# A fused retention, gating and expert block on one core: the last projection block ordered by token tiles, only the last expert pair summed by products, and unread products around the first gather

## The diff under test

- The last block of w_out (steps 56 to 63) goes by token tiles: tile 0 through all eight steps, then tile 1, and so on. Its last four raw slices and low parts have memory of their own, so their loads wait for no slot. Transposes and logits of earlier tiles are put between the products, and VectorE routes each tile by itself.
- The loads of ring slots 1 to 3 are issued in one go behind the dense loads.
- Only pair 15 goes by products; 15 pairs are sent by indirect transfers.
- The last pair's gate and up weights come in two halves of the rows, and its products wait for each half. Adding back goes by token tiles, tiles 0 and 1 between the last pair's spreading and its low parts; the last sums, squares, scaling and store go by tiles too. The squares are of whole rows.
- TensorE does 8, 6 and 12 products of 128x512 whose results nobody reads, before the first row sums, before the second, and before the first transposes of gathered rows.

```diff
-SUMMED = NGROUP - 1
+KEEP_BUSY = (8, 6, 12)
+SUMMED = 1
+LATE = NSTEP - ND
+END = LATE + NT * ND
...
-        beside += [(58 + t, ("xT", t, 0)) for t in range(NT)]
-        beside += [(NSTEP - 1, ("logits", t, 0)) for t in range(2)]
-        beside += [(NSTEP, ("xT", t, 1)) for t in range(2)]
...
+        beside += [(LATE + 4 + 2 * t, ("xT", t, 0)) for t in range(NT)]
+        beside += [(LATE + 9, ("logits", 0, 0)), (LATE + 11, ("xT", 0, 1)),
+                   (LATE + 13, ("logits", 1, 0)), (LATE + 15, ("logits", 0, 1)),
+                   (LATE + 18, ("xT", 1, 1)), (LATE + 20, ("logits", 2, 0)),
+                   (LATE + 22, ("logits", 1, 1)), (LATE + 26, ("xT", 2, 1)),
+                   (LATE + 28, ("logits", 3, 0)), (LATE + 29, ("logits", 2, 1)),
+                   (END, ("xT", 3, 1)), (END, ("logits", 3, 1)), (END, ("ranks",))]
...
+            for slot in (1, 2, 3):
+                gate_up(slot, slot, s_wgu[slot // 2])
+                down(slot, slot, s_wd[slot // 2])
...
-            group(NGROUP - 1, LAST - GP)
+            sp.wait_ge(s_gu, NPAIR - GP)
+            for half in range(2):
+                for i in range(2):
+                    for m, w in ((0, w_gate), (1, w_up)):
+                        sp.dma_start(wgu[i][:, m, half_rows(half)], w[NE - 2 + i][:, half_rows(half)]
+                                     ).then_inc(s_wlast[half], 16)
...
             for t in range(NT):
+                residual(1, t)
+                if 0 < t < NT - 1:
+                    route(t - 1)
+                if t == NT - 1:
+                    route(NT - 2)
+                rstd(1, slice(t, t + 1), 1 + t + 1).then_inc(s_rstd, 1)
+            route(NT - 1)
...
                 spreading(P, s_spread)
+                add_back(0)
+                add_back(1)
                 for c in range(2):
...
-            add_back(0)
-            add_back(1)
-            dve.wait_ge(s_back, TOPK * NT)
-            add_pair(NGROUP - 1, LAST - 1, banks=last_sum_bank)
+            add_last(0)
+            add_last(1)
+            add_back(2)
+            add_last(2)
+            finished(0)
+            add_back(3)
+            add_last(3)
+            for t in range(1, NT):
+                finished(t)
...
+            for turn in range(LATE, END + 1):
+                if turn < END:
+                    t, k = divmod(turn - LATE, ND)
+                    step(LATE + k, (t,))
+                while todo and todo[0][0] == turn:
+                    do(todo.pop(0)[1])
...
+                def between(k):
+                    if last and k == 3:
+                        pe.wait_ge(s_wlast[1], 64)
...
+            def keep_busy(n):
+                for _ in range(n):
+                    pe.matmul(bk[4][:, :], ones, consth[:, H_NUMBER:H_NUMBER + S],
+                              start=True, stop=True)
+            keep_busy(KEEP_BUSY[0])
             pair_rows(0, 0)
+            keep_busy(KEEP_BUSY[1])
             pair_rows(0, 1)
+            keep_busy(KEEP_BUSY[2])
             pair_half(0, 0, 0)
             pair_half(0, 0, 1)
```

More of the change, by code:

```diff
@@ L233, in build @@
         gates = sb("gates", [P, TOPK, NT])
+        gain_row_at = at["next"]
         gain_row = sb("gain_row", [P, D])
@@ L275, in build @@
         w_raw = place("w_raw", [P, RAW, R], F32, arena)
+        raw_lo = place("raw_lo", [P, RAW, R], F32R, arena)
+        late_at = [spread_at, gain_row_at, gain_row_at + 2 * KiB, onehot_at]
+        late_raw = [place(f"late_raw{i}", [P, R], F32, late_at[i]) for i in range(RAW)]
+        late_lo = [place(f"late_lo{i}", [P, R], F32R, late_at[i]) for i in range(RAW)]
         w_hi = place("w_hi", [P, RAW, R], F32R, arena + 8 * KiB)
@@ L435, in build @@
         g_prep = sem("general_preparation_steps")
+        s_late = [sem(f"late_raw_loaded{i}") for i in range(RAW)]
+        g_ss = sem("general_squares_summed")
+        g_sd = sem("general_deviation_made")
+        g_rstd = sem("general_final_scale_made")
+        g_out = sem("general_rows_finished")
+        g_stored = sem("general_output_stored")
+        s_wlast = [sem(f"last_weights_loaded{half}") for half in range(2)]
         s_zero = sem("zero_tile_made")
@@ L568, in wait_down_read @@
             after(eng, s_y, r, 2, sent_before(r, q))
-            after(eng, s_ylo, r, 2, sums_before(r, q))
+            if sums_before(r, q):
+                eng.wait_ge(s_ylo, 2 * sums_before(r, q))
         def comes(r, q):
@@ L615, in wait_raw @@
                 eng.wait_ge(s_first[g - RAW], 16)
+            elif g >= LATE + RAW:
+                eng.wait_ge(s_late[g % RAW], 16)
             else:
@@ L619, in raw_loaded @@
         def raw_loaded(g):
+            if g >= LATE + RAW:
+                return s_late[g % RAW]
             return s_first[g - RAW] if RAW <= g < ND else s_raw[g % RAW]
@@ L666, in _ @@
                     down(0, 0, s_wd[0])
[L668 to L683, removed]
+            aux.wait_read(sp, ("mT", NT - 2, 0))
+            aux.wait_read(sp, ("mT", NT - 1, 0))
+            for slot in (1, 2, 3):
+                gate_up(slot, slot, s_wgu[slot // 2])
+                down(slot, slot, s_wd[slot // 2])
             main.wait_full(sp, (NB - 1, NT - 1))
@@ L711, in _ @@
                 group(r, GP)
-            group(NGROUP - 1, LAST - GP)
+            sp.wait_ge(s_gu, NPAIR - GP)
[4 more added lines that the diff above has]
+                                     ).then_inc(s_wlast[half], 16)
+            sp.wait_ge(s_down, 2 * (NPAIR - GP))
+            for i in range(2):
+                down(i, NE - 2 + i, s_wd[0])
             sp.wait_ge(s_down, 2 * (NPAIR - 2))
@@ L719, in _ @@
                     sp.dma_start(y_in[:, pick, t, :], y_rows[row:row + P, :]).then_inc(s_yin[t], 16)
-            sp.wait_ge(s_down, 2 * NPAIR)
+            for t in range(NT):
+                sp.wait_ge(s_out, t + 1)
+                sp.dma_start(out[0, tokens(t), :], outrow[:, t, :]).then_inc(s_stored, 16)
+            sp.wait_ge(s_stored, 16 * NT)
             with if_crowded(sp):
@@ L728, in _ @@
                     down(0, e, g_w)
[L729 to L732, removed]
+                for t in range(NT):
+                    sp.wait_ge(g_out, t + 1)
+                    sp.dma_start(out[0, tokens(t), :], outrow[:, t, :]).then_inc(g_stored, 16)
+                sp.wait_ge(g_stored, 16 * NT)
         @block.scalar
@@ L847, in _ @@
                         transposed_high("mT", mT_hi, t, 0)
[L848 to L858, removed]
+            act.activation(root_loaded[:], eps, ACT.Sqrt)
+            act.wait_ge(s_cleared, 16 * 2 * ND)
+            for t in range(NT):
+                main.wait_read(act, (NB - 2, t))
+                half_squares(t, 0)
                 read_aux(("xT", t, 0), xT[:, half_rows(0), tokens(t)])
@@ L905, in group @@
                     after(act, s_sent, r, 16, sent_before(r, q))
-                    after(act, s_sum, r, SUMS, sums_before(r, q))
+                    if sums_before(r, q):
+                        act.wait_ge(s_sum, SUMS * sums_before(r, q))
                     if by_sums(r, q):
@@ L912, in _ @@
             group_loop(act, group)
+            act.activation(root_again[:], eps, ACT.Sqrt)
+            for t in range(NT):
+                act.wait_ge(s_added, SUMS * (SUMMED - 1) + 2 * t + 2)
+                sum_squares(t, 2, xs[0][:])
+                act.wait_ge(s_ss, NT + t + 1)
+                deviation(2, slice(t, t + 1), stat[:, 6, t:t + 1], eps)
             with if_crowded(act):
@@ L923, in _ @@
                 act.wait_ge(g_added, SUMS * NE * NWIN)
[L926 to L936, removed]
+                for t in range(NT):
+                    if t:
+                        act.wait_ge(g_ss, t)
+                    act.activation(xs[0][:], x[:, t, :], ACT.Square, accum_out=stat[:, 6, t:t + 1]
+                                   ).then_inc(g_ss, 1)
+                act.wait_ge(g_ss, NT)
+                act.activation(stat[:, 7], stat[:, 6], ACT.Sqrt, scale=1.0 / D, bias=eps
+                               ).then_inc(g_sd, 1)
         @block.gpsimd
@@ L1188, in gate_tokens, with residual @@
                 ins.then_inc(aux.done(item), 1)
[L1190 to L1196, removed]
+            def residual(c, t):
+                item = (NB_IN + c, t)
+                main.wait_full(dve, item)
+                part = x[:, t, c * R:(c + 1) * R]
+                dve.tensor_tensor(part, main.bank(item)[:, :], part, ALU.add
+                                  ).then_inc(main.done(item), 1)
             for g in range(ND, NSTEP):
@@ L1250, in _ @@
                         transposed_low("mT", mT_hi, mT_lo, t, 0)
-                if g == 59:
-                    residual(0)
+            for t in range(NT):
+                residual(0, t)
             dve.wait_ge(s_hss, NT)
@@ L1256, in _, with route @@
                               ).then_inc(s_hbias, 1)
[L1257 to L1262, removed]
```

(131 more changed lines are left out.)

86 lines of the change are left out of this document (31 added, 55 removed).

## The computation

```python
h = rmsnorm(x, norm_mix_gain)                       # x: 512 tokens x 1024
proj = h @ w_in                                     # 1024 x 3072
ret = retention(q, k, v, gate, positions, ...)      # 4 heads of 128, chunks of 128
sgu = spatial_gating(gelu(u), gelu(vs), ...)        # chunks of 128
x = x + concatenate([ret, sgu]) @ w_out             # 1024 x 1024
t = rmsnorm(x, norm_ffn_gain)
# routing: the best of 4 groups, then the best 2 of its 8 experts for each token
for each of 32 experts e:                           # w_gate_up, w_up: 1024 x 256; w_down: 256 x 1024
    y += (silu(t @ w_gate_up[e]) * (t @ w_up[e]) * gates[:, e]) @ w_down[e]
out = rmsnorm(x + y, final_norm_gain)
```

## Baseline

| what | before |
|---|---|
| median of three runs | 517.98 us |
| the profiled execution: its own time, its span | 521.34 us, 519.5 us |
| PE, DVE, ACT busy | 451.1, 237.9, 143.7 us |
| data moved | 141.80 MB, mean 273 GB/s |
| mean granted TensorE clock | 0.938 |
| share of the chain that ended last: PE, SPq, DVE, DMA | 74, 8, 8, 7% |

### One profiled run, no edit

How to read it: one execution, slowest core, us unless ns; L and a number is a source line. 1 busy time by engine, 2 the same in 40 slices (tenths; PEclk the granted TensorE clock), 3 DMA queues, 4 the chain that set the end, 5 groups by cost and what they waited for, 6 DMA issues and landing times.

```text
span 519.5 us, 6524 instructions
## 1 busy us (share of the span) xinstructions
PE 451.1 (87%) x2246; PEld 284.2 (55%) x2246; DVE 237.9 (46%) x617; ACT 143.7 (28%) x244; POOL 81.8 (16%) x82
## 2 busy tenths in 40 slices
PE   4899999999999699992789999999999998787821
PEld 3688888888888588892333334433433433233320
DVE  3736838347845744127243245336434622011196
ACT  3464336344262532654001110111111010111014
POOL 1403535002500300011111020110110011100000
PEclk9899999999999899995579999999999999899975
DMA  8523398622122139954779999999999999997624
GB/s 312 176 67 98 101 375 266 204 89 62 62 81 81 40 112 399 380 219 187 285 303 375 413 422 417 417 419 419 419 417 420 421 419 420 417 419 291 237 95 162
DMA packets 33402, 141.80 MB, mean 273 GB/s; under 512 B 5809, under 2 KB 6081, under 8 KB 21088
## 3 DMA queue, kind: packets, MB, share of 16 engines
q1 hardware_dynamic: 28224, 132.13, 64.5%
q0 software_dynamic: 4720, 9.14, 5.1%
q10 hardware_dynamic: 432, 0.19, 0.1%
HBM read 134.04 MB, written 14.68 MB: 286 GB/s over the span
## 4 chain that ended last, share of the span: by engine, by line
PE 74%; SPq 8%; DVE 8%; DMA 7%; issue 2%; ACT 1%; DVEq 0%; POOLq 0%; ACTq 0%
PE ps_bank L1713 17%; PE ps_bank L1662 11%; PE ps_bank L1664 11%; PE ps_bank L1663 11%; PE ps_bank L1741 8%; DMA sb_wgu<-in_w_expert_up 5%; SPq L637 3%; PE ps_bank L1724 3%; PE ps_bank L1546 3%; PE ps_bank L1706 3%; SPq L644 2%; SPq L634 2%; PE ps_bank L1557 2%; PE ps_bank L1628 2%; DVE sb_x L1456 1%
## 5 line engine op out<-in xcount | busy, mean ns | idle before, releaser
L1713 PE MATMUL ps_bank<-sb_wgu,sb_xsT 128*64 128x512 f32 x512 | 123.4, 622 | 10.0 <-DMA sb_wgu<-in_w_expert_up 9.1
L1713 PEld LDWEIGHTS ps_bank<-sb_wgu,sb_xsT 128*64 128x64 f32 x512 | 38.7, 142 | 77.2 <-issue 76.9
L1662 PE MATMUL ps_bank<-sb_w_hi,sb_hT_hi 128*128 128x512 f32 x176 | 71.7, 407 | 2.2 <-DVE sb_w_lo L1072 2.2
L1664 PE MATMUL ps_bank<-sb_w_hi,sb_hT_lo 128*128 128x512 f32 x176 | 69.7, 396 | 0.0
L1663 PE MATMUL ps_bank<-sb_w_lo,sb_hT_hi 128*128 128x512 f32 x176 | 69.6, 396 | 0.0
L1741 PE MATMUL ps_bank<-sb_wd,sb_actT 128*64 128x512 f32 x256 | 60.3, 613 | 9.0 <-DVE sb_actT L1417 5.1
L1072 DVE SCALAR_TENSOR_TENSOR sb_w_lo<-sb_w_raw,sb_gmix,sb_w_hi 128x512 fp32r<-128x512 f32 x44 | 38.2, 887 | 50.8 <-ACT sb_w_hi L770 50.7
L1411 DVE TENSOR_TENSOR sb_acts<-sb_silu_g,ps_bank 128x256 f32<-128x256 f32 x16 | 6.7, 421 | 117.4 <-ACT sb_silu_g L883 117.4
L770 ACT ACTIVATE sb_w_hi<-sb_w_raw,sb_gmix 128x512 fp32r<-128x512 f32 x44 | 31.4, 721 | 64.4 <-PE ps_bank L1664 38.5
L883 ACT ACTIVATE sb_silu_g<-ps_bank 128x256 f32<-128x256 f32 x16 | 6.2, 385 | 143.0 <-PE ps_bank L1713 143.0
L1007 POOL DMA_INDIRECT sb_xs<-hx_rows,sb_row_of x16 | 16.3, 1018 | 160.3 <-DVE sb_row_of L1347 141.8
(11 more groups left out here) (194 smaller groups left out, 584.8 us busy)
## 6 DMA issues: line engine op xcount, KB each, us to landing
sb_wgu<-in_w_expert_gate_up SPq DMA_DIRECT2D x32, 1024.0 KB, 16.1
sb_wgu<-in_w_expert_up SPq DMA_DIRECT2D x32, 1024.0 KB, 18.9
sb_wd<-in_w_expert_down SPq DMA_DIRECT2D x32, 1024.0 KB, 21.3
sb_w_raw<-in_w_in SPq DMA_DIRECT2D x44, 256.0 KB, 3.1
y_rows<-sb_wide SPq DMA_DIRECT2D x16, 256.0 KB, 4.1
sb_w_raw<-in_w_out SPq DMA_DIRECT2D x16, 256.0 KB, 2.7
sb_y_in<-y_rows SPq DMA_DIRECT2D x8, 512.0 KB, 7.2
sb_x<-in_x SPq DMA_DIRECT2D x4, 512.0 KB, 6.0
```

The costliest lines, as they stand in the source:

```text
L1662: pe.matmul(dst, high[:, k, tokens(t)], w_hi_of(g), start=first, stop=False)
L1664: ins = pe.matmul(dst, low[:, k, tokens(t)], w_hi_of(g), start=False, stop=last)
L1713: ins = pe.matmul(gate_up_bank[half, :], xsT[:, k, half], wgu[slot][:, :, k, :], start=(k == 0), stop=(k == ND - 1))
```

## A guess before measuring

Serial chains were taken to bound both ends and transfers at 420 GB/s the middle. 4.4 - 1.9 + 5.5 = 8.0 us off 518 gave 510 us, range 504.5 to 515.5 us.

## Measured

The kernel now needs 1.6% more time.

The changed kernel took 527.05 us (median of four runs, 526.81 to 528.67), the kernel before 518.32 us (four runs, 516.53 to 520.48) beside it: a ratio of 1.0156, with a 95% interval of 1.0113 to 1.0198. It is slower, where I had forecast 510 us. The profiled executions have spans of 525.0 and 519.5 us, 5.5 us apart. That execution of the kernel before took 521.34 us, longer than any of its four timed runs, so the traces show less of a difference than the medians do.

The account below looks back on a forecast made before the run.

Parts of the forecast that it names:

- The end of the last block moves later by about as much as the work behind it shrinks.: Dense end to first pair: logits and transposes of three tiles join the last block, leaving routing of one tile behind it.
- The scaled rows still queue behind slot 4; the gather begins about 1 us earlier.: Before the first pair: scaled rows wait behind slot 4, also issued later; the 4.47 us gather begins about 1 us earlier.
- The unread products bring the first gate and up products to full clock, 2.4 us less.: First pair: unread products raise the clock beforehand, so gate and up products take about 7.0 us instead of 9.40.
- Refills that start earlier are kept in a stretch that transfers bound.: After the first pair: refills start earlier by the time gained, and this is kept, 4.4 us in all.
- Three more sends cost 1.9 us, and taking three sums off TensorE gives nothing.: Middle, limited by transfers: 0.8 MB more sent at 420 GB/s costs 1.9 us; less TensorE work gains nothing.
- The last weights in halves bring 4.4 us.: End: the last pair does half of its 8.78 us of products before the last half of its weights lands.
- Adding back earlier is worth 1.1 us.: End: half of 9.16 us of adding back moves ahead of the sums; waiting for rows leaves 1.1 us counted.
- 3.4 us for the first stretch: Dense part to first gate and up products: gather about 1 us earlier and products 2.4 us shorter.
- 1 us for what follows: Behind the first gate and up products: the raised clock saves perhaps 1 us more.
- -1.9 for the middle: First refills to last weights, transfers full at 420 GB/s: three more pairs sent lose 1.9 us.
- 5.5 for the end: Serial chain behind the last weights: 4.4 us from weights in halves and 1.1 us from earlier adding back.
- My strongest way to slower: Block stalls, unread products delaying row sums, and sends holding back weights give 522 us; chance of over 0.5% slower 0.06.

## Looking back

### Why the prediction was wrong

The main cause of the measured outcome is the token-tile order of the last w_out block. With that block, its loads and its routing put back and everything else left changed, the kernel took 519.04 us against 519.68 for the kernel before (ratio 0.9985), where the full change took 527.05 against 518.32 (1.0156). The block now carries the logits and transposes of three tiles and ends at 233.0 us in place of 225.5. Slot 4 of the ring of expert weights shares its memory with the block's inputs, so until then the transfer engines stand still (2 GB/s from 225.4 to 233.0). Then 3 MB for slot 4 go out only 3.4 us ahead of the scaled rows; the last of these lands after 10.8 us, and the gather of the first pair's rows begins at 251.2 for 245.2. From 225 to 290 the changed kernel moves 18.3 MB, the one with the old block 20.9. What is missing by then isn't made up, since from 290 to 460 both move all they can (418 and 419 GB/s): the weights of pair 14, the last but one, are there at 470.3 and 463.3.

- **The end of the last block moves later by about as much as the work behind it shrinks.** Right: the block ends 7.5 us later and the row numbers of the first pair are made 0.6 us later (244.6 for 244.0). For the row numbers the change was neutral, not a gain.
- **The scaled rows still queue behind slot 4; the gather begins about 1 us earlier.** This is the step that failed. I named the queue and gave it no price. Before, slot 4's loads had a lead of 8.2 us, more than the 7.5 us that 3.1 MB take at 420 GB/s (my estimate); with 3.4 us of lead more than half of them was still in front. The gather came 6.0 us later and not 1 us earlier. With the stores issued ahead of slot 4's loads it began at 244.9, and with those loads put behind the gather at 245.8. The Trainium skill, page "DMA: Bandwidth & Descriptors", section "Queues, rings and completion order", says that each DMA engine takes a ring's descriptors in order; the trace agrees, with 10.5 us from issue to landing for one store behind the loads and 3.3 us ahead of them.
- **The unread products bring the first gate and up products to full clock, 2.4 us less.** Right as a mechanism and void in this kernel. TensorE stood idle for 6.13 us between them and the gathered rows, the mean granted clock from 251.2 to 258.4 was 0.56, and the products took 9.0 us; without any unread products they took 9.05. With the old block the idle time was 0.90 us and they took 7.09 us at full clock (2.4 GHz), 2.3 us less than the 9.40 of before. The Trainium skill, page "TensorE: Matmul & The Clock Gate", section "What's actually happening", says that the throttled state is the default and activity releases it; the two traces agree.
- **Refills that start earlier are kept in a stretch that transfers bound.** Only half right, and it matters: what is carried along is the bytes already moved, and not the refill's start. With slot 4 loaded behind the gather the first products ended at 259.4, as early as with the old block, and the kernel took 526.75 us all the same, because slot 4's 3 MB had not moved before 250 (120 GB/s from 225 to 250, 232 in the changed kernel).
- **Three more sends cost 1.9 us, and taking three sums off TensorE gives nothing.** The second part is right: TensorE is 9 us less busy and its waits for gate and up weights grew from 9.1 to 19.8 us. The first part is a little small: the sends moved 0.80 MB more, and the share of the 16 engines that their queue took went from 5.1% to 5.5% of the span, 2.4 us. With the old block, where first products ended 2.7 us earlier than before, pair 14 began at 463.3 as before, so this and a little more used up what the earlier start had brought. The changed kernel moved 1.3 MB less than before from 225 to 290, and 0.5 MB of what it did move was the final gain row, which the kernel before loads at 25 us. So 1.8 MB (4.3 us at 419 GB/s) and 2.4 us of sends make 6.7 of the 7.0 us by which pair 14 is late.
- **The last weights in halves bring 4.4 us.** Too large: from pair 14's first gate and up products to the end of pair 15's it took 24.3 us before and 21.3 after, 3.0 us. The wait for the second half never came. TensorE was busy with pair 14 until 484.8, whose products ran 8.8 us at a mean clock of 0.81 for 7.1 before.
- **Adding back earlier is worth 1.1 us.** The wrong sign. The rows to add were asked for at 491.68, VectorE waited for them ahead of the low parts of the last results, and TensorE for the low parts, 5.53 us. From the end of the last gate and up products to VectorE's last instruction it took 28.7 us before and after, so the new order of the end gained nothing. With the first two tiles' adds behind the low parts that stretch was 27.3 us and the kernel took 524.67 us (ratio 1.0097 for 1.0156, the intervals overlapping a little). Reading a flag behind the last store took 0.8 us more: with the flag read ahead of the stores it was 3.9 us for 4.7 from VectorE's last instruction to the end, in the traces alone.

In terms of the sum: I had 3.4 us for the first stretch and 1 us for what follows, and in the traces the first products ended 5.5 us later; -1.9 for the middle, and it lost a further 1.5; 5.5 for the end, and from pair 14's first products to the end the gain was about 1.5 (54.7 us for 56.1). Together that is the 5.5 us by which the span grew. My strongest way to slower had stalls in the block and sends that cost more than their bytes, 522 us; the stall was there and small (TensorE 1.2 us idle until 204.7), the sends cost about their bytes, and the queue in front of the scaled rows was not in it.

### What to carry to other kernels

Where transfers bound the stretch that follows, keep a ledger of bytes: a change ahead of it is worth the bytes moved by the time the transfers are full, and work moved into a block that keeps a buffer occupied is paid for in transfers that can't start, even if the critical result comes at the same time. When a buffer comes free later, check what its load will be in front of: here 3 MB of weights whose products began 55 us later delayed 2 MB of rows that the next step waited for. Unread products that hold the clock are worth something only if the real ones follow closely: here with 0.7 and 0.9 us idle between them, and not with 3.2 or 6.1.

### What the runs showed that I had not expected

- The same logit products were cheaper inside the block: eight of them took 0.81 us in the changed kernel's chain, where the 32 behind the block took 4.56 us before, 1.14 for eight. But inside the block they stand ahead of the release of slot 4: seven such groups, 5.7 us, are most of the 7.5 us by which it is free later.
- Starting the gather at 244.9 beside slot 4's loads made it take 6.83 us in place of 4.3 to 4.5 us, nearly half of the 5.4 us that the order of the stores had won.
- Behind the same unread products, the first gate and up products took 7.09 us where TensorE had been idle for 0.90 us (old block) or 0.71 us (slot 4 loaded behind the gather), and 8.86 us where it had been idle for 3.22 us (stores ahead of slot 4).
